# Merge gates in another order, with the attention's branch among them, in a two-layer hybrid decoder step

**Trace summary.** The page is one execution under the profiler, slowest core; times in us unless marked ns, Lnnn a source line. Parts: engine busy times, 40 slices in busy tenths (PEclk is TensorE's granted clock), DMA queues, the critical chain, the costliest instruction groups (busy, mean ns, idle before and its releaser), DMA issues.

```text
span 1098.9 us, 19480 instructions
## 1 busy us (share of the span) xinstructions
PE 1052.1 (96%) x7950; PEld 999.5 (91%) x7950; DVE 796.6 (72%) x1433; ACT 538.1 (49%) x961; POOL 70.6 (6%) x67
## 2 busy tenths in 40 slices
PE   5999999999999999999979999999998989999997
PEld 3999889888898999999979998998898989999996
DVE  4577896864798778775565879877658877877563
ACT  3546565333535556553344456642444445655432
POOL 0010000222100000000000200012330000000000
PEclk9999999987999999999989999998999999999998
DMA  9654546353455675556476555463554557666561
GB/s 258 145 139 122 133 111 164 94 153 95 145 154 153 166 227 170 171 163 180 144 181 156 156 114 142 119 176 90 135 162 133 169 136 233 179 180 179 163 184 47
DMA packets 318498, 168.13 MB, mean 153 GB/s; under 512 B 25174, under 2 KB 317334, under 8 KB 318218
## 3 DMA queue, kind: packets, MB, share of 16 engines
q1 hardware_dynamic: 318266, 165.83, 54.7%
q10 hardware_dynamic: 144, 1.07, 0.2%
HBM read 160.38 MB, written 9.71 MB: 155 GB/s over the span
## 4 chain that ended last, share of the span: by engine, by line
PE 78%; DVE 10%; ACT 5%; DMA 3%; issue 3%; SPq 0%; DVEq 0%
PE ps_tile L860 15%; PE ps_tile L861 15%; PE ps_tile L862 15%; PE work L860 7%; PE work L862 7%; PE work L861 7%; DVE w_lo L1691 2%; DVE uc L1792 2%; ACT w_hi L1243 2%; DMA w_raw<-in_w_in 2%; PE work L1052 1%; ACT scores L1373 1%; PE work L1085 1%; PE work L1087 1%; PE work L1065 1%
## 5 line engine op out<-in xcount | busy, mean ns | idle before, releaser
L1691 DVE TENSOR_TENSOR w_lo<-w_raw,w_hi 128x1024 fp32r<-128x1024 f32 (+1 forms) x288 | 343.6, 1200 | 125.5 <-ACT w_hi L1243 125.3
L1243 ACT ACTIVATE w_hi<-w_raw 128x1024 fp32r<-128x1024 f32 (+1 forms) x288 | 295.0, 1027 | 202.9 <-DMA w_raw<-in_w_in 98.0
L860 PE MATMUL ps_tile<-h_hi,w_hi 128*128 128x280 f32 (+2 forms) x944 | 287.4, 304 | 10.2 <-DVE h_lo L1701 10.2
L861 PE MATMUL ps_tile<-h_lo,w_hi 128*128 128x280 f32 (+2 forms) x944 | 280.2, 297 | 0.0
L862 PE MATMUL ps_tile<-h_hi,w_lo 128*128 128x280 f32 (+2 forms) x944 | 279.6, 296 | 0.0
L860 PEld LDWEIGHTS ps_tile<-h_hi,w_hi 128*128 128x128 f32 (+1 forms) x944 | 182.7, 194 | 16.2 <-issue 13.8
L861 PEld LDWEIGHTS ps_tile<-h_lo,w_hi 128*128 128x128 f32 (+1 forms) x944 | 182.5, 193 | 1.2
L862 PEld LDWEIGHTS ps_tile<-h_hi,w_lo 128*128 128x128 f32 (+1 forms) x944 | 182.2, 193 | 0.6
L1792 DVE SCALAR_TENSOR_TENSOR uc<-u_pad,vec,uc 128x272 f32<-128x272 f32 x240 | 125.9, 578 | 0.1
L860 PE MATMUL ps_tile<-xg_hi,w_hi 128*128 128x280 f32 (+1 forms) x368 | 107.1, 291 | 6.4 <-DVE x L1749 6.4
L862 PE MATMUL ps_tile<-xg_hi,w_lo 128*128 128x280 f32 (+1 forms) x368 | 106.7, 290 | 0.0
(11 more groups left out here) (337 smaller groups left out, 1879.9 us busy)
## 6 DMA issues: line engine op xcount, KB each, us to landing
w_raw<-in_w_in SPq DMA_DIRECT2D x98, 512.0 KB, 4.0
w_raw<-in_w_ffn_gate SPq DMA_DIRECT2D x44, 512.0 KB, 3.9
w_raw<-in_w_ffn_up SPq DMA_DIRECT2D x44, 512.0 KB, 3.9
w_raw<-in_w_ffn_down SPq DMA_DIRECT2D x32, 512.0 KB, 3.6
w_raw<-in_w_out SPq DMA_DIRECT2D x16, 512.0 KB, 3.6
w_raw<-in_w_ffn_down SPq DMA_DIRECT2D x14, 384.0 KB, 3.5
w_raw<-in_w_in SPq DMA_DIRECT2D x20, 256.0 KB, 3.7
c_head<-in_state_mlstm_c SPq DMA_DIRECT2D x8, 512.0 KB, 3.8
```

What stands on the lines that cost most here:

```text
L860: mm(out, hi[:, k, :], a_hi[:, k0 + k, f:T], start=first, stop=False, skip_group_check=True)
L861: mm(out, hi[:, k, :], a_lo[:, k0 + k, f:T], start=False, stop=False, skip_group_check=True)
L1243: go(h, r, ACT.Copy).then_inc(w_hi_ready, 1)
L1691: tt(lo, r, h.bitcast(F32), ALU.subtract).then_inc(w_split[n % SLOTS], 1)
```

**Timings so far.**

| | before |
|---|---|
| runs, us | 1096.15, 1100.52, 1105.27 |
| median, us | 1100.52 |
| the profiled execution's own time, us | 1100.75 |
| its span in the trace, us | 1098.9 |
| TensorE busy, share of the span | 96% |
| VectorE busy | 72% |
| ScalarE busy | 49% |
| granted TensorE clock, mean over the span | 0.97 |
| chain that ended last: TensorE / VectorE / ScalarE / DMA | 78% / 10% / 5% / 3% |

**Task.**

```python
h = rmsnorm(x, w['norm1_g'])
(q_m, k_m, v_m, i_pre, f_pre, o_pre, glu_a, glu_b, q_a, k_a, v_a, g_pre) = split_cols(h @ w['w_in'])
...
y_a = (jax.nn.sigmoid(o_pre) * hm.reshape(bsz, ln, W_M).astype(x.dtype)) @ w['w_mlstm_out']   # mLSTM
u = glu_a * jax.nn.sigmoid(glu_b)
uc, conv_new = causal_dwconv(u, conv_buf, w['w_dconv'], w['b_dconv'])                         # 31 taps
y_b = jax.nn.silu(layernorm(uc, w['ln_conv_g'], w['ln_conv_b'])) @ w['w_conv_out']            # convolution
...
y_c = oa.reshape(bsz, ln, H_A * DH_A) @ w['w_attn_out']                                       # windowed attention
gates = jax.nn.sigmoid(g_pre + w['b_merge'])
g_a, g_b, g_c = gates[..., :D_MODEL], gates[..., D_MODEL:2 * D_MODEL], gates[..., 2 * D_MODEL:]
x = x + (g_a * y_a + g_b * y_b + g_c * y_c) @ w['w_out']
```

**Modification.** The eight g_c tiles are projected first, then the eight of g_b, then yc (steps 47 to 50), then the eight of g_a (51 to 58), then yb and ya in their old places. Since `merged` can't be written while the taps run, yc goes in place into the tiles of g_c, and yb's sum reads it there. Which gates are opened in their take and which in groups is worked out anew: the last group, four tiles of g_a, is opened at step 59, not 52, and VectorE waits for each branch's gates apart.

```diff
--- before.py
+++ after.py
@@ -151,12 +151,21 @@
         for i in range(count):
             add(kind, i, KD, P, [(kind, i)])
     add("if", 0, KD, 8, [("if", 0)])
-    for kind, count in (("km", 4), ("vm", 4), ("qm", 4), ("o", 4), ("g", 24)):
+    for kind, count in (("km", 4), ("vm", 4), ("qm", 4), ("o", 4)):
         for i in range(count):
             add(kind, i, KD, P, [(kind, i)])
-    for kind in ("yc", "yb", "ya"):
+
+    def branch(kind):
         for i in range(4):
             add(kind, i, KC, 2 * P, [(kind, 2 * i), (kind, 2 * i + 1)])
+
+    for i in (*range(2 * KD, 3 * KD), *range(KD, 2 * KD)):
+        add("g", i, KD, P, [("g", i)])
+    branch("yc")
+    for i in range(KD):
+        add("g", i, KD, P, [("g", i)])
+    branch("yb")
+    branch("ya")
     for i in range(KD):
         add("out", i, KD, P, [("out", i)])
     for i in range(KF):
@@ -230,8 +239,8 @@
 
 
 GATES_1, GATES_2 = 34, 50
-OPENED = [t for t in range(3 * KD) if GATES_1 < STEP["g", t] < ML_AT[0] + 1 or STEP["g", t] > GATES_2]
-UNOPENED = [(0, 4), (13, 17), (17, 20)]
+OPENED = [t for t in range(3 * KD) if GATES_1 < STEP["g", t] <= ML_AT[0] or GATES_2 < STEP["g", t] <= 54]
+UNOPENED = [(16, 20), (13, 16), (4, 8)]
 assert sorted(OPENED + [t for a, b in UNOPENED for t in range(a, b)]) == list(range(3 * KD))
 
 
@@ -1540,7 +1549,6 @@
                         open_merge_gates(1)
                     if n == 52:
                         square_conv()
-                        open_merge_gates(2)
                     if n == 53:
                         denominators()
                     if n == 55:
@@ -1550,6 +1558,8 @@
                         take_n()
                     if n == 57:
                         silu_conv()
+                    if n == 59:
+                        open_merge_gates(2)
                     if n == 60:
                         ml_his()
                     if kind == "ya":
@@ -1731,11 +1741,14 @@
                         o = ts(if_rows[:, :], bank[0:8, 0:T], bias_if, None, ALU.add)
                     elif kind == "yc":
                         if t == 0:
-                            dve.wait_ge(gates_open, value("gates_open", l, 4))
+                            dve.wait_ge(gates_open, value("gates_open", l, 2))
                             dve.wait_ge(took_act, value("took_act", l, ACT_NO["g", 3 * KD - 1] + 1))
-                        o = tt(merged[:, t, f:T], src, gates[:, 2 * KD + t, f:T], ALU.mult)
+                        o = tt(gates[:, 2 * KD + t, f:T], src, gates[:, 2 * KD + t, f:T], ALU.mult)
                     elif kind in ("yb", "ya"):
                         u = t if kind == "yb" else KD + t
+                        if t == 0:
+                            dve.wait_ge(gates_open, value("gates_open", l, 3 if kind == "yb" else 4))
+                            dve.wait_ge(took_act, value("took_act", l, ACT_NO["g", 2 * KD - 1 if kind == "yb" else KD - 1] + 1))
                         if u >= 2:
                             dve.wait_ge(merged_ready, value("merged_ready", l, u - 1))
                         else:
@@ -1774,7 +1787,8 @@
                     o.then_inc(took_dve, 1)
                     if kind in ("yb", "ya"):
                         dve.wait_ge(took_dve, value("took_dve", l, DVE_NO[tile] + 1))
-                        tt(merged[:, t, f:T], merged[:, t, f:T], prod[:, t % 2, f:T], ALU.add).then_inc(merged_ready, 1)
+                        old = gates[:, 2 * KD + t, f:T] if kind == "yb" else merged[:, t, f:T]
+                        tt(merged[:, t, f:T], old, prod[:, t % 2, f:T], ALU.add).then_inc(merged_ready, 1)
 
                 def taps(first, count):
```

**Outcome.** The kernel now needs 0.7% more time.

| | before | after |
|---|---|---|
| median of 20 runs, us | 1097.51 | 1105.97 |
| lowest to highest, us | 1091.79 to 1105.27 | 1103.0 to 1111.7 |
| the profiled execution's own time, us | 1100.75 | 1103.9 |
| its span, us | 1098.9 | 1102.1 |

The ratio is 1.007, 95% interval 1.0053 to 1.0087: slower by 5.8 to 9.5 us.

A forecast was written before the change was run, and what follows sets the result against it. The prediction took TensorE to bound the kernel. Gains of 3.1 + 1.4 us against losses of 1 + 2 us left some 1.5 us net, for 1099 us, with a range of 1092 to 1106.

The forecast's parts named there:

- TensorE has the same work, and only waits and perhaps its clock can move: Whole kernel: same matmuls, yb at step 59 and ya at 63; waits within reach 7.1 us over both layers.
- The 3.1 us that TensorE waited for the takes of the attention's branch mostly go: TensorE's waits for yc's takes: 3.1 us mostly go, as VectorE no longer takes yc between the norm's pieces.
- Two takes of 0.71 us a pair leave the chain before the convolution's low parts: Ahead of conv_lo in each layer: two takes leave, 1.4 us gained; the weight split of 1.23 us stays.
- About 1 us lost in all because VectorE's takes come beside the taps: Steps 47 to 50: eight takes a layer, some 0.36 us each, join the taps on VectorE; 1 us given back.
- The late opening of four gate tiles costs ScalarE a table load in idle time: Step 59: the late opening costs ScalarE a further table load, in idle time.
- About 1 us a layer lost because SiLU and root wait for the end of their step's matmuls: Steps 55 to 58: ScalarE's gate takes precede root and SiLU; about 1 us a layer lost on conv_lo.
- 3.1 and 1.4 us gained: Gains in the sum: 3.1 us from yc's takes, 1.4 us from two takes leaving the chain ahead of conv_lo.
- The low clock belongs to the mLSTM's small matmuls: The clock's low stretch, 0.59 in its window, stands with the mLSTM's small matmuls, which stay where they are.
- its strongest way to slower: Before yb: late SiLU and conv_hi, TensorE stands 5 us a layer, clock falls, 1113 us; slower by over 1%: 0.07.

**Why the prediction was wrong.**

The prediction was 1099 us, no change to speak of, with a small net gain of 1.5 us. The kernel became slower by 0.7% (1105.97 against 1097.51 us; interval 0.53 to 0.87%).

**Main cause.** In steps 55 to 58 ScalarE now takes a gate tile out of PSUM where VectorE took the attention's products before. ScalarE works in program order, so its table load and the SiLU of the convolution stand behind the matmuls of step 57 and the take. TensorE's wait for the convolution's operands (the hole) grew from 1.3 to 4.0 us in each layer, and behind the hole its clock was granted at half. Holding ScalarE in the same way in the kernel before, with nothing else of the change, made it slower by 0.69% (0.44 to 0.94%). Putting the norm's root and the SiLU ahead of the takes in the changed kernel brought it to 1.0011 (0.9982 to 1.0041) of the kernel before, and filling the hole with useless matmuls to 0.9983 (0.9960 to 1.0006).

**Point by point.**
- *TensorE has the same work, and only waits and perhaps its clock can move.* Right.
- *The 3.1 us that TensorE waited for the takes of the attention's branch mostly go.* Right: they are gone from the trace. That they shorten the kernel was wrong, as told below.
- *Two takes of 0.71 us a pair leave the chain before the convolution's low parts.* Right: the low parts now follow the weight split directly. It is small beside the table load that came in.
- *About 1 us lost in all because VectorE's takes come beside the taps.* No such wait appeared, and with the wait before the convolution's branch taken away in both kernels, the changed one was not the slower (1.0000 and 1.0026 of the kernel before).
- *The late opening of four gate tiles costs ScalarE a table load in idle time.* The trace agrees: after it and one weight split ScalarE stood idle for 4.3 us before its next work.
- *About 1 us a layer lost because SiLU and root wait for the end of their step's matmuls, set against 3.1 and 1.4 us gained: 1.5 us net to the good.* This step failed, by size and by the way it was summed. The mechanism and the table load were named. But counted from the first matmul of step 56, the SiLU of layer 0 begins 2.1 us later: 0.9 us because the normalised rows come later, the norm's root and its table load standing behind the take of step 55, and 1.2 us because the load, which lay in ScalarE's idle time while VectorE normalised, now stands between the gate take and the SiLU. The two takes give back 0.7 us. And TensorE, freed of its waits for the attention's takes, comes to the hole sooner, so what was gained there is waited out again here: gain and loss are on one path, and can't be summed as if each stood alone. In the two traces the convolution's products begin 1.3 us later in layer 0 and at the same distance in layer 1: 1.4 us lost up to there, in place of a gain.
- *The low clock belongs to the mLSTM's small matmuls, which stay, so the sum has no term for it.* This step failed too, and by the estimate below it is the larger one. The new hole brings a stretch of its own at 1.2 GHz: in layer 0 of the profiled execution 3.4 us are lost there, where before nothing was. The useless matmuls in the hole show its weight: they leave the start of the convolution's products where it was (14.10 and 13.84 us after the first matmul of step 56, with and without them), and yet the 0.7% is gone with them. The forecast had the clock only as its strongest way to slower, with a hole of 5 us and 1113 us; hole and clock came, and the rise was 8.5 us where that way had 12.5 over the 1100.52 us then known. Nor does the low clock ahead of the hole stay in its place: from 231 to 278 us the granted clock was 0.78 in the trace before, and 0.96 in that of the same kernel with ScalarE held.

The Trainium skill, page "TensorE: Matmul & The Clock Gate", section "HAM oscillation — how this bites in real kernels", describes waits between groups of matmuls after which the next group starts at half clock. This case's trace agrees: 10 or 11 matmuls in 2 us behind the hole of 3.9 us, against 18 without it.

**What stays open.** That the hole is the cause is shown; how its cost divides between the standing and the clock is an estimate. The mean granted clock of each run averages 0.968 in the 20 runs of the changed kernel, 0.973 in 35 runs of the kernel before on one chip and 0.975 in 24 on another; that of the 20 runs of before in the main comparison isn't recorded. Among the runs of the kernel before, a mean clock lower by 0.001 goes with some 0.8 us more. By these numbers 4 to 6 of the 8.5 us are the clock, and the 1.4 us by which the convolution's products begin later are some of the rest. How long the half clock lasts differs between the two layers of one trace (3.4 and 1.7 us lost), and in layer 1 the kernel before lost 1.7 us as well, so a single trace can't price it. Nor is any half clock behind the hole a loss of 0.7%: the traces of two kernels that lost next to nothing, with the SiLU moved up and without the wait before the convolution's branch, show 1.6 to 1.7 us of it in each layer.

**What to carry to other kernels.**

When the result of an operation is taken out of PSUM by another engine than before, look at what stands behind that take in the new engine's program order: a take that waits for the end of a step's matmuls holds up everything after it, a table load too that so far lay in idle time. Put the work that another engine will wait for ahead of such a take, where no bank needs the take sooner. A wait that goes away ahead of another wait on the same path may buy nothing. And price a new wait of TensorE with the matmuls that follow it: several short waits that become one long one can cost more than their sum says.

**What the runs showed of the hardware.**

A hole of 3.9 us in an otherwise busy TensorE was followed by about 6 us at a granted clock of 0.50 in layer 0 of the changed kernel (3.4 us lost), and one of 4.0 us in its layer 1 by a shorter stretch (1.7 us lost). Two shorter waits with matmuls between them went either way in the kernel before: 1.0 and 1.3 us cost no clock in layer 0, 1.9 and 1.3 us cost 1.7 us in layer 1. With ScalarE held there, a wait of 2.6 us behind another of 1.7 us was enough for half clock, and with the SiLU moved up in the changed kernel one of 2.5 us with no other shortly before it. Useless matmuls in the hole kept the clock at 1.00, and the changed kernel with 28 of them in each layer ran faster than without.
